# A hybrid layer on eight cores: own rows projected before and during attention, gate sums in attention, three output blocks begun at the mLSTM end

## The edit

The weights of the output gate (O_M) now come ahead of those of the mLSTM values (V_M). The first half of the output gate of the own rows is projected at the end of the first stage; the second half and the own rows' values are projected in attention, in pieces of half a row between the units. To make room in PSUM, the two sets of score banks become one. The gate sums move into attention too, and the prefix rows of the mLSTM use three banks in turn. On the cores that own fewer than 320 tokens (`early_mix` 3), three of the eight column blocks of the output projection are begun at the end of the mLSTM, over both halves of the tokens at once, with six of their eight row tiles; the other two row tiles follow in the last stage.

```diff
+        self.per_bank = BANK // self.mine
+        self.early_mix = 0 if own == 320 else 3
-    V_A, K_A, Q_A, V_M, O_M, HEADS, OUT, FFN, DOWN = 0, 1, 2, 3, 5, 7, 12, 15, 15 + FF_TILES
+    V_A, K_A, Q_A, O_M, V_M, HEADS, OUT, FFN, DOWN = 0, 1, 2, 3, 5, 7, 12, 15, 15 + FF_TILES
+EARLY_TILES, LATE_TILES = (5, 6, 7, 0, 1, 2), (3, 4)
...
 def stage_projections(k):
                 for u in range(len(units)):
                     unit(u)
+                pe.wait_ge(k.w_split, 2 * Weights.O_M + 2)
+                hi, lo = k.cut(Weights.O_M)
+                for i, t in enumerate(own_tiles):
+                    s, n = sh.tiles[t]
+                    for c in range(KT):
+                        mm = three(pe, ps_v[i][0:n, 0:D_M // 2], k.x_hi[:, c, s:s + n], k.x_lo[:, c, s:s + n], hi[:, c, :], lo[:, c, :], c == 0, c == KT - 1)
+                    mm.then_inc(row_done, 1)
...
 def stage_attention(k):
+    rows = [(j, i) for j in (Weights.O_M + 1, Weights.V_M, Weights.V_M + 1) for i in range(NO)]
+    PIECES = 2 * len(rows)
+    piece_at = lambda u: range(u * PIECES // U, (u + 1) * PIECES // U)
-        ps_s = [ctx.enter_context(nc.psum_tensor(f"{sh.name}_a_ps_s{i}", [P, 2 * BANK], F32)) for i in range(2)]
+        ps_s = ctx.enter_context(nc.psum_tensor(f"{sh.name}_a_ps_s", [P, 2 * BANK], F32))
+        ps_u = [ctx.enter_context(nc.psum_tensor(f"{sh.name}_a_ps_u{i}", [P, BANK], F32)) for i in range(2)]
+                def row_piece(q):
+                    r, half = divmod(q, 2)
+                    j, i = rows[r]
+                    ...
+                    for c in range(half * KT // 2, (half + 1) * KT // 2):
+                        mm = three(pe, ps_u[r % 2][0:n, 0:Weights.COLS[j]], k.x_hi[:, c, s:s + n], k.x_lo[:, c, s:s + n], hi[:, c, :], lo[:, c, :],
+                                   c == 0, c == KT - 1)
-                    bank = ps_s[u % 2]
-                    if u >= 2:
-                        pe.wait_ge(s_added, u - 1)
+                    bank = ps_s
+                    if u >= 1:
+                        pe.wait_ge(s_added, u)
                 far_scores(0)
                 scores(0)
+                far_scores(1)
                 scores(1)
-                far_scores(1)
+                row_piece(0)
+                row_piece(1)
                 scores(2)
+                for q in range(2, FRONT):
+                    row_piece(q)
                 turn(0)
                 for u in range(U):
                     if u + 1 < U:
                         turn(u + 1)
                     weigh(u)
+                    for q in piece_at(u):
+                        if q >= FRONT:
+                            row_piece(q)
+                    if u == U - 3:
+                        gate_sums()
                     if u + 3 < U:
                         scores(u + 3)
...
 def stage_mlstm(k):
-    rows = [(Weights.V_M + half, NP + i) for half in range(2) for i in range(NO)]
-    rows += [(Weights.V_M + half, t) for half in range(2) for t in range(NP)]
-    rows += [(Weights.O_M + half, NP + i) for half in range(2) for i in range(NO)]
+    rows = [(Weights.V_M + half, t) for half in range(2) for t in range(NP)]
-                    if r >= 2:
-                        pe.wait_ge(*row_kept(r - 2))
+                    if r >= 3:
+                        pe.wait_ge(*row_kept(r - 3))
+                def early_mix(m):
+                    j, bank = Weights.OUT + m // 3, m // sh.per_bank
+                    hi, lo = k.cut(j)
+                    ...
+                    for i in EARLY_TILES:
+                        three(pe, k.late_banks[bank][:, to], hi[:, i, at], lo[:, i, at], k.mix[:, 0, i, :], k.mix[:, 1, i, :],
+                              i == EARLY_TILES[0] and m % sh.per_bank == 0, False)
+                early_mixes = {G: [0], G + 3: [1], G + 6: [2]} if sh.early_mix else {}
                 for g in range(G + 6):
                     if g < G:
                         unit(g)
+                    for part in early_mixes.get(g, []):
+                        early_mix(part)
...
 def stage_mix_and_ffn(k):
+                    todo = LATE_TILES if is_early(e) else range(KT)
-                    for i in range(KT):
+                    for i in todo:
```

More of the change, by code:

```diff
@@ L442, in _ @@
                         k.split_high(act, Weights.Q_A, (v_ready, NT))
+                    if u in (k_units, k_units + 1):
+                        k.split_high(act, Weights.O_M, (unit_ready, k_units), [u - k_units])
                     unit_high(u)
+                act.wait_ge(v_low, NT)
+                act.wait_ge(gates_kept, NT)
+                act.wait_ge(v_out[0], 16 * len([o for o in own_tiles if o % VR == 0]))
+                for i, t in enumerate(own_tiles):
+                    n = sh.tiles[t][1]
+                    act.wait_ge(row_done, i + 1)
+                    nc.scalar.activation(k.o_gate[0:n, i, 0:D_M // 2], ps_v[i][0:n, 0:D_M // 2], ACT.Copy, scale=k.rstd_tok[0:n, t:t + 1]).then_inc(o_kept, 1)
             @block.vector
@@ L598, in stage_attention @@
     units = [(pair, qt, a) for pair in range(PAIRS) for qt in range(len(sh.q_tiles)) for a in range(2)]
-    U, PROBS = len(units), 3
-    SPLITS = [1, 2, 8, 9]
+    U, PROBS, NT, FRONT = len(units), 3, sh.n_tiles, 4
+    NO, NP = sh.own_tiles, sh.pre_tiles
+    rows = [(j, i) for j in (Weights.O_M + 1, Weights.V_M, Weights.V_M + 1) for i in range(NO)]
+    PIECES = 2 * len(rows)
+    piece_at = lambda u: range(u * PIECES // U, (u + 1) * PIECES // U)
+    first_unit = lambda r: next(u for u in range(U) if 2 * r < (u + 1) * PIECES // U)
+    last_unit = lambda r: next(u for u in range(U) if 2 * r + 2 <= (u + 1) * PIECES // U)
+    SPLITS = {Weights.V_M: 1, Weights.V_M + 1: last_unit(NO - 1) + 1}
+    LOADS = {2: Weights.V_M, 5: Weights.V_M + 1}
+    assert all(last_unit(r) < U for r in range(len(rows)))
     NEAR_KEYS = NEAR + sh.own
@@ L637, in _ @@
+                    if u == 4:
+                        for i in range(4):
+                            sp.dma_start(sums[i], d["sums"][i, :, :]).then_inc(sums_in, 16)
+                    if u in LOADS:
+                        k.load_weights(sp, LOADS[u])
+                k.load_weights(sp, Weights.HEADS)
             @block.tensor
             def _(pe):
+                def row_piece(q):
+                    r, half = divmod(q, 2)
+                    j, i = rows[r]
+                    s, n = sh.tiles[NP + i]
+                    hi, lo = k.cut(j)
+                    if not half:
+                        if i == 0:
+                            pe.wait_ge(k.w_split, 2 * j + 2)
+                        if r >= 2:
+                            pe.wait_ge(row_kept, r - 1)
+                    for c in range(half * KT // 2, (half + 1) * KT // 2):
+                        mm = three(pe, ps_u[r % 2][0:n, 0:Weights.COLS[j]], k.x_hi[:, c, s:s + n], k.x_lo[:, c, s:s + n], hi[:, c, :], lo[:, c, :],
+                                   c == 0, c == KT - 1)
+                    if half:
+                        mm.then_inc(row_ready, 1)
@@ new lines, in gate_sums @@
+                def gate_sums():
+                    pe.wait_ge(far_kept, U // 2)
+                    pe.wait_ge(sums_in, 64)
+                    pe.wait_ge(lf_step, 2)
+                    flat = lambda a: a.rearrange("p t h -> p (t h)")
+                    zero, at = 2 * P, 2 * P + NP * H_M
+                    nc.tensor.matmul(ps_f[:, zero:at], sums[0], flat(k.lf[:, 0:NP, :]), start=True, stop=True, skip_group_check=True)
+                    nc.tensor.matmul(ps_f[:, at:at + NT * H_M], sums[1], flat(k.lf[:, :, :]), start=True, stop=True, skip_group_check=True)
+                    for i in range(NO):
+                        at = 2 * P + (NP + NT + i) * H_M
+                        carried = sh.own_rows(i) if i else 0
+                        mm = nc.tensor.matmul(ps_f[:, at:at + H_M], sums[3 if i == NO - 1 else 2], k.lf[:, NP + i, :], start=True, stop=not carried,
+                                              skip_group_check=True)
+                        for before in range(i if carried > 0 else 0):
+                            mm = nc.tensor.matmul(ps_f[0:carried, at:at + H_M], sums[1][:, 0:carried], k.lf[:, NP + before, :], start=False,
+                                                  stop=before == i - 1, skip_group_check=True)
+                    mm.then_inc(sums_ready, 1)
@@ L715, in _, with keep_row, softplus @@
             def _(act):
+                def keep_row(r):
+                    j, i = rows[r]
+                    n = sh.tiles[NP + i][1]
+                    of, scale = ps_u[r % 2][0:n, 0:Weights.COLS[j]], k.rstd_tok[0:n, NP + i:NP + i + 1]
+                    act.wait_ge(row_ready, r + 1)
+                    if j >= Weights.V_M:
+                        h0, h1 = (0, 3) if j == Weights.V_M else (3, 5)
```

(99 more changed lines are left out.)

304 lines of the change are left out of this document (127 added, 177 removed).

## The program it belongs to

```python
def hybrid_layer(x, params, conv_buf, C0, n0, m0, kv_past):
    a = rms_norm(x, g_mix_pre)
    z = a @ w_in
    qk_pre, v_m, o_m, gates, q_a, k_a, v_a = jnp.split(z, cuts, axis=-1)
    qk, new_conv = causal_conv(qk_pre, conv_buf, w_conv)
    qk = jax.nn.silu(qk)
    ...
    gates = gates.astype(f32) + b_gates.astype(f32)
    h_m, C, n, m = mlstm_chunkwise(q_m, k_m, v_m.reshape(B, T, H_M, HD_M),
                                   gates[..., :H_M], jax.nn.log_sigmoid(gates[..., H_M:]), C0, n0, m0)
    h_m = rms_norm(h_m.astype(x.dtype), g_mh.reshape(H_M, HD_M)).reshape(B, T, D_M)
    h_m = jax.nn.sigmoid(o_m) * h_m
    ...
    h_a = dilated_attention_prompt(q_a, k_a, v_a, slopes)
    mix = jnp.concatenate([h_m, h_a.astype(x.dtype).reshape(B, T, D_A)], axis=-1) @ w_out
    x = x + rms_norm(mix, g_mix_post)
    hf = rms_norm(x, g_ffn_pre)
    f = (jax.nn.silu(hf @ w_gate) * (hf @ w_up)) @ w_down
    x = x + rms_norm(f, g_ffn_post)
```

## Where the time went without the edit

| what | value |
|---|---|
| runs before | 752.15, 742.89, 751.76 us (median 751.76) |
| profiled execution | 752.15 us, span of its slowest core (core 4) 750.4 us |
| spans of cores 0 to 7 | 734.0, 739.5, 736.4, 700.2, 750.4, 738.2, 738.1, 738.9 us |
| mean granted TensorE clock of cores 1 and 4 | 0.909 and 0.935 of full speed |
| PE, PEld, DVE, ACT, POOL busy on core 4 | 665.3, 499.8, 410.4, 289.0, 157.3 us |

### One profiled run, no edit

The page is one execution under the profiler, slowest core; times in us unless marked ns, Lnnn a source line. Parts: engine busy times, 40 slices in busy tenths (PEclk is TensorE's granted clock), DMA queues, the critical chain, the costliest instruction groups (busy, mean ns, idle before and its releaser), DMA issues. The chain is left out here.

```text
span 750.4 us, 14024 instructions; the slowest of 8 cores (700.2 to 750.4 us)
## 1 busy us (share of the span) xinstructions
PE 665.3 (89%) x5729; PEld 499.8 (67%) x5753; DVE 410.4 (55%) x819; ACT 289.0 (39%) x564; POOL 157.3 (21%) x221
## 2 busy tenths in 40 slices
PE   1889899788979999999899999667898999999983
PEld 0455466567756567876575666447887888888982
DVE  3667252455624321433777778735458877775422
ACT  2655131344532110232344344445445554544500
POOL 0345300011110000001123123242453322230121
PEclk9999999877999997999999999967899999999997
DMA  6996330223250200222111021117214766777001
GB/s 193 254 323 202 62 104 15 75 77 119 64 189 24 85 1 1 71 63 80 34 57 39 30 96 48 48 65 266 81 58 169 225 197 197 213 257 235 28 20 44
DMA packets 27668, 82.70 MB, mean 110 GB/s; under 512 B 5643, under 2 KB 10683, under 8 KB 27288
## 3 DMA queue, kind: packets, MB, share of 16 engines
q1 hardware_dynamic: 26564, 78.09, 32.8%
q0 software_dynamic: 1024, 3.55, 1.9%
HBM read 77.96 MB, written 3.66 MB: 109 GB/s over the span
## 5 line engine op out<-in xcount | busy, mean ns | idle before, releaser
L238 DVE TENSOR_TENSOR share_f_w_cut<-share_f_w_raw,share_f_w_cut 128x1024 bf16<-128x1024 f32 (+1 forms) x60 | 89.1, 1525 | 26.9 <-ACT share_f_w_cut L230 26.8
L250 PE MATMUL share_f_ps<-share_f_h_in,share_f_w_cut 128*128 128x264 bf16 (+2 forms) x384 | 100.9, 269 | 2.4 <-DVE share_f_hf L2044 1.9
L251 PE MATMUL share_f_ps<-share_f_h_in,share_f_w_cut 128*128 128x264 bf16 (+2 forms) x384 | 100.8, 269 | 0.0
L252 PE MATMUL share_f_ps<-share_f_h_in,share_f_w_cut 128*128 128x264 bf16 (+2 forms) x384 | 100.8, 269 | 0.0
L250 PE MATMUL share_m_ps_u<-share_w_cut,share_x_hi 128*128 128x384 bf16 (+7 forms) x256 | 77.9, 304 | 3.5 <-PEq L196 3.4
L251 PE MATMUL share_m_ps_u<-share_w_cut,share_x_hi 128*128 128x384 bf16 (+7 forms) x256 | 77.8, 304 | 0.0
L252 PE MATMUL share_m_ps_u<-share_w_cut,share_x_lo 128*128 128x384 bf16 (+7 forms) x256 | 77.8, 304 | 0.0
L230 ACT ACTIVATE share_f_w_cut<-share_f_w_raw 128x1024 bf16<-128x1024 f32 (+1 forms) x60 | 65.4, 1135 | 26.0 <-PE share_f_ps L252 24.0
L251 PE MATMUL share_m_ps_u<-share_x_lo,share_w_cut 128*128 128x512 bf16 (+3 forms) x200 | 63.6, 318 | 1.4 <-issue 1.3
L238 POOL TENSOR_TENSOR share_w_cut<-w_raw,share_w_cut 128x1024 bf16<-128x1024 f32 (+1 forms) x16 | 39.8, 2490 | 112.9 <-ACT share_w_cut L230 112.9
L252 PE MATMUL share_m_ps_u<-share_x_hi,share_w_cut 128*128 128x512 bf16 (+3 forms) x199 | 63.0, 317 | 0.0
(11 more groups left out here) (331 smaller groups left out, 1658.7 us busy)
## 6 DMA issues: line engine op xcount, KB each, us to landing
share_f_w_raw<-in_weights SPq DMA_DIRECT2D x44, 512.0 KB, 4.4
share_f_w_raw<-in_weights SPq DMA_DIRECT2D x16, 704.0 KB, 5.6
w_raw<-in_weights SPq DMA_DIRECT2D x10, 768.0 KB, 4.8
w_raw<-in_weights SPq DMA_DIRECT2D x14, 512.0 KB, 4.2
share_p_x_tok_then_unit<-in_share_x_rows SPq DMA_DIRECT2D x11, 512.0 KB, 6.2
share_a_bias_then_probs<-in_share_bias SPq DMA_DIRECT2D x12, 406.0 KB, 3.5
share_mix<-in_share_x_turned SPq DMA_DIRECT2D x7, 512.0 KB, 8.7
w_raw<-in_weights SPq DMA_DIRECT2D x4, 640.0 KB, 4.0
```

What stands on the lines that cost most here:

```text
L238: (engine or self.nc.vector).tensor_tensor(cut[:, 1, half * n:half * n + n], self.raw(p)[0][:, 0:n], cut[:, 0, half * n:half * n + n], ALU ...
L250: pe.matmul(out, w_hi, x_hi, start=first, stop=False, skip_group_check=True)
L251: pe.matmul(out, w_hi, x_lo, start=False, stop=False, skip_group_check=True)
L252: return pe.matmul(out, w_lo, x_hi, start=False, stop=last, skip_group_check=True)
```

## Forecast, written ahead of the run

TensorE was taken to bound every core: core 4 goes from 750 by 25 to 725 us, and core 1, from 739.5 us with 7.4 and some 3 us gained, sets the end at 729 us, between 716 and 743 us.

## On the chip

Run time went up by 2.7%.

The changed kernel takes 766.42 us (median) where the kernel before takes 745.97 us in the same comparison: a ratio of 1.0273, with a 95% interval of 1.0235 to 1.031. The medians in this document are of all executions, and the ratios that have an interval leave out the few executions that ran clearly longer than the others of their kernel, mostly with the cores of one die at a lower granted clock. Every core is slower in the profiled executions: cores 0 to 7 have spans of 761.7, 768.1, 759.4, 718.3, 762.5, 748.3, 752.9 and 766.5 us. Core 1 is the slowest now, so its trace is read here.

A forecast was written before the change was run, and what follows sets the result against it.

The forecast's parts named there:

- the gain can only come from holes: TensorE, every core: moving the own rows' matmuls removes none, so only holes, some with a lower clock, can give time.
- The clock: Attention: a gain from the clock, estimated at 5 us on core 4 and some 3 us on core 1.
- Holes of attention filled by own rows: Attention: own rows put work between units, for 7 us on core 4 and 7.4 us on core 1.
- The early output blocks: Core 4, the mLSTM's end: new matmuls fill idle time; 27 us would go, half counted, 13 us.
- The way to a slower kernel: Attention: each unit's scores wait for the previous addition; 29 us lost on core 4, about 768 us; slower with 0.04.

## Review

### Why the prediction was wrong

Forecast were 729 us and a faster kernel; the kernel became slower by 2.7% (1.0235 to 1.031), at 766.42 us.

**The main cause, which the prediction didn't name.** Each float32 weight is cut into a high part, which ScalarE computes, and a low part. The change also moved the low parts of two value weights in attention from GpSimd to VectorE. VectorE must wait there for ScalarE's high part, ScalarE computes that behind its keeping of the far scores (the scores against the distant keys, which it copies out of PSUM), and in every second unit of attention the far scores are TensorE's last job. VectorE's scaling of the probabilities, which TensorE's next transposition needs, stands behind the low part. So TensorE waited for itself: 15.4 us on core 1 in place of 5.2 us, and its granted clock in the attention stretch fell from 0.89 to 0.82. With nothing but these low parts put back on GpSimd the changed kernel took 747.63 us, 0.9995 of the kernel before (0.9966 to 1.0024). With the low parts left on VectorE and ScalarE's high parts set ahead of its keeping of the far scores and of the own rows it took 753.19 us. With the low parts moved to VectorE and nothing else, the kernel before went from 747.82 to 762.96 us.

The step that failed is "the gain can only come from holes": the prediction looked at which holes would be filled, priced one new wait, that for the single set of score banks, and put the wait that the moved low parts make at nothing, without a reason. In its place the runs showed an attention stretch that this wait made 27.0 us longer on core 1.

**The clock.** The prediction counted a few microseconds of clock as a gain. It was the larger part of the loss: with the low parts back on GpSimd the attention stretch of core 1 is 27.0 us shorter for the same matmuls, 8.9 us in idle time and 18.1 us in busy time, as the clock rose from 0.82 to 0.95. The Trainium skill, page "TensorE: Matmul & The Clock Gate", section "HAM oscillation — how this bites in real kernels", tells of the same: waits between short bursts of matmuls send the clock back to half. The trace agrees: on core 1 of the changed kernel TensorE was busy for 1.57 of the 4 us from 144 to 148 us, and the clock fell from 1.00 there to 0.52 in the next 4 us, and to 0.50 after that.

**Holes of attention filled by own rows (7.4 us of waits on core 1, 7 us on core 4).** This failed even without the loop. With the low parts back on GpSimd and the rest of the change in place, TensorE's waits on core 1 for the scaled probabilities and at the change of head pairs, 5.2 and 2.2 us before, are 3.8 and 3.0 us. A wait of 5.9 us for the addition of the scores has joined them (0.6 us before); it is the wait that the single set of score banks puts into TensorE's order. On core 4 these three waits were 4.3, 0.8 and 0 us and are 2.3, 1.9 and 2.1 us. The moved rows gained nothing: on core 1 the time up to attention grew by 7.3 us with three rows more, the attention stretch by 20.7 us with seven more, and the stretch behind it shrank by 27.9 us with ten fewer, which is a sum of 0.1 us. That is 2.4, 3.0 and 2.8 us for a row, so a row costs in attention what it saved later. The rows stand at a fixed place of each unit, behind the weighing; the waits stand ahead of the transposition and at the change of head pairs. On core 4 the forecast also counted 4.7 us of idle time from 140 to 160 us, of which 1.7 us stand ahead of the first matmul of attention, at the change of stage and not between units.

**The early output blocks (13 us on core 4).** Measured is nothing: with the low parts on GpSimd in both kernels, the stretch of core 4 from the last own products of the mLSTM to the feed-forward block took 37.2 us with the early blocks and 37.1 us without. The term was mis-sized from the start, by adding up matmuls' durations. These are windows of the kernel before on core 4 (stretch, length, busy us of PE, PEld, DVE, ACT and POOL with counts, granted clock, DMA share, GB/s); the first holds the end of the output projection and the first blocks of feed-forward, whose matmuls have the same widths, and the second is within the feed-forward block:

```profile
540.00:560.00 20.00, 18.15 (x263) 17.31 (x261) 11.39 (x30) 11.29 (x35) 12.30 (x22) 0.91 0.16 51
600.00:650.00 50.00, 50.00 (x447) 43.48 (x445) 37.08 (x46) 25.09 (x37) 14.54 (x19) 1.00 0.64 192
```

In the first, 263 matmuls of mostly 128 and 136 columns share 18.15 us, 69 ns each, while one alone is recorded with 219 to 249 ns; in the second, one with 264 columns takes 50 us / 447 = 112 ns, and is recorded with 276 ns. By these rates, as an estimate, the 108 matmuls that left the last stage were worth 7.5 us and not 27 us, and the 54 that came 6.0 us and not 15 us: 1.5 us in all. In the stretch at the mLSTM's end TensorE was busy for 1.3 us less with the early blocks and idle for 1.4 us more, with 3.4 us of waits for ScalarE, which weren't there without them. The Trainium skill, page "Perfetto Trace Analysis", section "Identifying the Most-Contended Engine", says that matmul busy time is no good measure of how near TensorE is to its peak, since matmuls are pipelined. The trace agrees: 447 matmuls recorded with 276 ns each, 123 us in sum, fill 50.00 us of busy time.

**The way to a slower kernel.** The prediction priced a kernel that the single set of score banks holds up at 768 us. The time came near that by chance, in another way: one set alone, in the kernel before, gave a ratio of 1.0036 (0.9991 to 1.0082).

Not shown is what makes up the difference between 15 us for the low parts alone and 20 us for the whole change. One lesser new wait, of 4.4 us for the clearing of a PSUM bank at the start of the mLSTM on core 1, wasn't tried by itself.

### What to carry to other kernels

Before moving work to another engine, write down what stands ahead of it in each engine's order, and follow the waits round: work off the critical path becomes part of it when an engine that is on the path must wait for it in order. Holes of up to 5 us can cost more in clock than in time: here 18.1 us against 8.9 us. Size a moved matmul by the rate of a busy stretch (its length over its matmuls), never by the mean duration of one.

### What the runs showed of the hardware

The granted clock can take long to come back. In the changed kernel on core 1 TensorE was recorded busy without a break from 160 to 176 us, and the windows of 4 us read 0.50, 0.50, 0.50 and 0.57 before the next read 1.00. It can come back sooner as well. With the low parts on GpSimd, the same core kept 1.00 from 140 to 160 us, through two windows with holes, fell in the next, and was back at 1.00 from 168 us on (columns: stretch, length, busy us of PE, PEld, DVE, ACT and POOL with counts, granted clock, DMA share, GB/s):

```profile
152.00:156.00 4.00, 2.59 (x36) 1.94 (x34) 2.05 (x3) 1.64 (x4) 1.79 (x1) 1.00 0.00 0
156.00:160.00 4.00, 2.28 (x26) 1.71 (x24) 0.00 (x0) 0.00 (x0) 0.00 (x0) 1.00 0.89 268
160.00:164.00 4.00, 2.22 (x6) 1.16 (x6) 3.01 (x6) 1.09 (x2) 0.00 (x0) 0.57 0.47 183
164.00:168.00 4.00, 4.00 (x50) 3.33 (x49) 2.27 (x4) 2.14 (x4) 0.00 (x0) 0.58 0.09 15
168.00:172.00 4.00, 4.00 (x39) 3.23 (x38) 0.96 (x3) 2.08 (x4) 0.00 (x0) 1.00 0.27 96
```
